# The first block's queries in front of the last key tile, with part of Pool's key work on DVE

## The diff under test

The four prologue units now run on PE in front of the last tile of the keys' stage, in other PSUM banks. ACT squares the QA units out of PSUM, and DVE multiplies all four with the tables straight from PSUM. DVE adds up the two QB units and Pool the two QA units, which it also scales. `qT` is filled before the last tile's keys are turned, and the scores wait for the last keys only at the last pair of key tiles. In the keys' stage DVE multiplies by the gain itself and takes one half of the rotated sum of `kb`; Pool no longer makes the gained key table. The query weights are staged with their QA and QB columns first.

```diff
-        self.prologue = [unit(k, 0, t, 0, b) for k, t, b in (
-            ("QA", 0, 7), ("QB", 0, 0), ("QA", 1, 1), ("QB", 1, 2))]
+        self.prologue = [unit(k, 0, t, 0, b, False) for k, t, b in (
+            ("QA", 0, 0), ("QB", 0, 1), ("QA", 1, 2), ("QB", 1, 4))]
...
+    q1 = [xr[0][:], xr[1][:]]
+    q2 = [mix[:, i, :, :].rearrange("p t c -> p (t c)").bitcast(F32) for i in range(2)]
...
+    tabL = Osb[:, 512:768]
...
@@ SyncE, tiles of the keys' stage
+                if T == 0:
+                    load_tq(0)
+                if T == sq.nt - 2:
+                    sp.wait_ge(s_p3, sq.tile0 + sq.nt - 2)
+                    for i in range(2):
+                        sp.wait_ge(d_hs[i], 16 * ((sq.tile0 + sq.nt) // 4))
+                    load_hq(0)
...
+            for t in range(2):
+                sp.wait_ge(s_qb, 2 * sq.idx + t + 1)
+                turn_q(0, t)
             turn_k(sq.nt - 1)
...
@@ Pool, keys
-            turn(kbf[j][:, 128:640], kt1[j], kt2[j], 8, s_kq)
+            d4 = kbf[j][:, 128:640].rearrange("p (h u d) -> p h u d", h=8, u=2)
+            pool.tensor_tensor(out=d4[:, :, 1, :], in0=halves(kt1[j])[:, :, 1, :], in1=halves(kt2[j])[:, :, 0, :],
+                               op=ALU.add)._wait_ge(own.sem, own.n).then_inc(s_kq, 1)
+            own.up(s_kq)
...
@@ Pool
+        def first_a(sq, x):
+
+            j = x.t
+            c, s_ = q1[j][:, 0:512], q2[j][:, 0:512]
+            pool.wait_ge(s_red, x.n + 1)
+            power(col(C_SSQ + 8 * j, 8), col(C_SSQ + 8 * j, 8), 8, 1.0 / HEAD_DIM, p_st)
+            pool.wait_ge(s_sev, x.u + 1)
+            turn(c, c, s_, 8, s_qf)
+            pool.tensor_tensor(out=qbf[:, j, 0:512].rearrange("p (h d) -> p h d", h=8),
+                               in0=c.rearrange("p (h d) -> p h d", h=8),
                                in1=col(C_SSQ + 8 * j, 8).unsqueeze(2).to_broadcast([128, 8, 64]), op=ALU.mult
                                )._wait_ge(own.sem, own.n).then_inc(s_qf, 1)
             own.up(s_qf)
...
@@ Pool, main loop
-            keys_tables(sq, 0)
             nwo = 0
             for T in range(sq.nt):
-                if T + 1 < sq.nt:
-                    keys_tables(sq, T + 1)
+                if T == sq.nt - 1:
+                    for x in sq.prologue:
+                        if x.kind == "QA":
+                            first_a(sq, x)
                 keys(sq, T)
+                if T == 0:
+                    for t in range(2):
+                        pool.wait_ge(d_tq[t], 16 * (sq.blk0 + 1))
+                        gained(t, tabQ[t])
...
@@ PE, called in front of the last tile of the keys' stage
+        def first_queries(sq):
+
+            if sq.idx == 0:
+                pe.wait_ge(a_wq, 8)
+            pe.wait_ge(s_va, sq.tile0 + sq.nt - 1)
+            for x in sq.prologue:
+                if x.bank == 4:
+                    pe.wait_ge(s_kb, sq.tile0 + sq.nt - 1)
+                for k in range(8):
+                    side(sq, x, k)
...
@@ PE, scores
+            if p == 0 and kb == sq.ni - 1:
+                for t in range(2):
+                    pe.wait_ge(d_kT[t], 16 * ((sq.tile0 + sq.nt) // 2))
...
@@ PE, between the stages
-                pe.wait_ge(d_kT[t], 16 * ((sq.tile0 + sq.nt + 1 - t) // 2))
+                pe.wait_ge(d_kT[t], 16 * ((sq.tile0 + sq.nt) // 2 - 1))
             pe.wait_ge(s_va, sq.tile0 + sq.nt)
             pe.wait_ge(s_vb, sq.tile0 + sq.nt)
             pe.wait_ge(s_kb, sq.tile0 + sq.nt)
             pe.wait_ge(a_wq, 16)
             pe.wait_ge(p_wo, 8)
             pe.wait_ge(p_set, 5)
-            for x in sq.prologue:
-                for k in range(8):
-                    side(sq, x, k)
             pe.wait_ge(s_sev, sq.prologue[-1].u + 1)
+            pe.wait_ge(s_q2, 2 * sq.idx + 2)
...
@@ ScalarE, in front of the copies of the last tile
+                if T == sq.nt - 1:
+                    for x in sq.prologue:
+                        if x.kind == "QA":
+                            act.wait_ge(s_side, x.u + 1)
+                            if x.n:
+                                act.wait_ge(s_red, x.n)
+                            act.activation(out=th[:], in_=bk(x.bank), func=AF.Square).then_inc(s_q2, 1)
...
@@ DVE, keys_a
-            dve.wait_ge(s_gt, gt_count(sq, T))
+            kg = t2[:, 384:512].rearrange("p (h d) -> p h d", h=2)
+            dve.tensor_tensor(out=kg, in0=ka, in1=gqk[:, 1, :].unsqueeze(1).to_broadcast([128, 2, 64]), op=ALU.mult
+                              )._wait_ge(own.sem, own.n).then_inc(v_st, 1)
+            own.up(v_st)
+            dve.wait_ge(d_tk[T % 4], 16 * ((g // 4) + 1))
             for u, c0 in ((0, 0), (1, 64)):
                 ins = dve.tensor_tensor(out=dsc[:, j * 256 + u * 128:j * 256 + (u + 1) * 128
-                                                ].rearrange("p (h d) -> p h d", h=2), in0=ka,
-                                        in1=gt[j][:, c0:c0 + 64].unsqueeze(1).to_broadcast([128, 2, 64]),
+                                                ].rearrange("p (h d) -> p h d", h=2), in0=kg,
...
@@ DVE, keys_b
+            if g >= 2:
+                dve.wait_ge(d_kT[T % 2], 16 * (g // 2))
+            dve.tensor_tensor(out=halves(kbf[j][:, 128:640])[:, :, 0, :], in0=halves(kt1[j])[:, :, 0, :],
+                              in1=halves(kt2[j])[:, :, 1, :], op=ALU.add
+                              )._wait_ge(own.sem, own.n).then_inc(s_kh, 1)
+            own.up(s_kh)
...
@@ DVE
+        def first_queries(sq):
+
+            for x in sq.prologue:
+                j = x.t
+                src = bk(x.bank).rearrange("p (h d) -> p h d", h=8)
+                hs = slice(0, 512) if x.kind == "QA" else slice(512, 1024)
+                c, s_ = q1[j][:, hs], q2[j][:, hs]
+                tab = gt[j][:] if x.kind == "QA" else tabQ[j][:, 128:256]
+                dve.wait_ge(s_gt, 2 * (sq.blk0 + 1))
+                if x.kind == "QA":
+                    dve.wait_ge(s_q2, 2 * sq.idx + j + 1)
+                    if x.n >= 2:
+                        dve.wait_ge(s_qf, 2 * x.n - 2)
+                    dve.tensor_reduce(out=col(C_SSQ + 8 * j, 8), in_=th[:].rearrange("p (h d) -> p h d", h=8),
+                                      axis=AXX, op=ALU.add)._wait_ge(own.sem, own.n).then_inc(s_red, 1)
+                    own.up(s_red)
+                dve.wait_ge(s_side, x.u + 1)
+                dve.tensor_tensor(out=c.rearrange("p (h d) -> p h d", h=8), in0=src,
+                                  in1=tab[:, 0:64].unsqueeze(1).to_broadcast([128, 8, 64]), op=ALU.mult
+                                  )._wait_ge(own.sem, own.n).then_inc(v_st, 1)
+                own.up(v_st)
+                dve.tensor_tensor(out=s_.rearrange("p (h d) -> p h d", h=8), in0=src,
+                                  in1=tab[:, 64:128].unsqueeze(1).to_broadcast([128, 8, 64]), op=ALU.mult
+                                  )._wait_ge(own.sem, own.n).then_inc(s_sev, 1)
+                own.up(s_sev)
+                if x.kind == "QB":
+                    if x.gb:
+                        dve.wait_ge(d_qT[j], 16 * x.gb)
+                    for u in range(2):
+                        ins = dve.tensor_tensor(out=halves(qbf[:, j, 512:1024])[:, :, u, :],
+                                                in0=halves(c)[:, :, u, :], in1=halves(s_)[:, :, 1 - u, :], op=ALU.add)
+                        if u == 0:
+                            ins._wait_ge(own.sem, own.n).then_inc(v_st, 1)
+                            own.up(v_st)
+                        else:
+                            ins.then_inc(s_qb, 1)
+                            own.up(s_qb)
...
@@ DVE, attention
+            if x.sv is not None and x in sq.units[0:3]:
+                dve.wait_ge(s_kq, sq.tile0 + sq.nt)
...
-            for x in sq.prologue:
-                copy_unit(x)
-                next(work, None)
```

More of the change, by code:

```diff
@@ L77, in __init__, with unit @@
         self.unit0 = count["all"]
-        def unit(kind, blk, t, half=0, bank=7):
+        def unit(kind, blk, t, half=0, bank=7, copied=True):
             n = count.get(kind, 0)
@@ L86, in unit @@
             last_in_bank[bank] = x.u
-            if kind in ("QA", "QB", "GA", "GB"):
+            if copied and kind in ("QA", "QB", "GA", "GB"):
                 x.sv = count.get("sv", 0)
@@ L138, in events @@
     def events(self):
-        out = [("unit", x) for x in self.prologue]
+        out = []
         for D in range(self.steps + 2):
@@ L236, in col, with tab_k, halves @@
         return sm[:, c:c + n]
+    def tab_k(sq, T):
+        return tabL if T == sq.nt - 1 else tabK[T % 4]
+    def halves(x):
+        return x.rearrange("p (h u d) -> p h u d", h=8, u=2)
     d_c = sem("d_consts")
@@ L276, in build_program @@
     s_kq = sem("pool_keys")
+    s_kh = sem("dve_kb_half")
+    s_q2 = sem("act_first_qa_squares")
+    s_qb = sem("dve_first_qb")
     s_qk = sem("pe_scores")
@@ L330, in stage @@
                 sp.wait_ge(a_wq, j - 1)
```

(76 more changed lines are left out.)

2 lines of the change are left out of this document (removed).

## The computation

```python
h = rmsnorm(x, g_norm)
qa, ka, va, ga, qb, kb, vb, gb = split(h @ w_in)
qa, ka = axial_rope(rmsnorm(qa), row, col), axial_rope(rmsnorm(ka), row, col)   # 8 and 2 heads of 64
oa = softmax(qa @ ka.T / 8) @ va * silu(ga)                                    # grouped queries
qb, kb = rope(qb, pos), rope(kb, pos)                                          # 4 heads, 2 maps of 64
w = softmax(qb1 @ kb1.T / 8) - lam * softmax(qb2 @ kb2.T / 8)
ob = rmsnorm(w @ vb) * (1 - lam_init) * silu(gb)
y = rmsnorm(x + concat(oa, ob) @ w_out, g_final)
```

## Baseline

| | |
|---|---|
| time, median of 3 runs | 3803.06 us (3796.95 to 3987.69) |
| the profiled execution's own time | 3799.26 us |
| its span, slowest core (core 7) | 3797.7 us (cores: 3785.7 to 3797.7) |
| granted TensorE clock, core 7 | 0.962 of full |
| busy: PE, DVE, ACT, Pool | 3208.2, 1587.1, 3080.1, 1763.2 us |

### Profiler output for the unedited kernel

One profiled execution on the slowest core, in us unless ns is written; L12 is line 12 of the kernel. 1 busy time (PEld: TensorE's weight loads), 2 busy tenths in 40 slices (PEclk: granted clock), 3 DMA queues, 4 the chain that ended last, 5 costly groups with the idle time before them and its releaser, 6 DMA issues.

```text
span 3797.7 us, 101981 instructions; the slowest of 8 cores (3785.7 to 3797.7 us)
## 1 busy us (share of the span) xinstructions
PE 3208.2 (84%) x41472; PEld 1999.1 (53%) x41472; DVE 1587.1 (42%) x3658; ACT 3080.1 (81%) x3542; POOL 1763.2 (46%) x2257
## 2 busy tenths in 40 slices
PE   3679899847799898477799999999999999999986
PEld 1245555523455555233466666666666666656653
DVE  2446666525466665265232333333333233323322
ACT  3278888922688888332799999999999999999995
POOL 3846656447466655387333443334333343233412
PEclk9889999979899999799899999999999999999998
DMA  9712122147122221498011101111011111111001
GB/s 255 210 34 52 46 74 46 43 131 172 34 46 49 65 57 38 116 230 190 10 33 40 41 19 35 41 38 43 19 35 40 39 38 24 35 38 41 19 30 34
DMA packets 318359, 244.81 MB, mean 64 GB/s; under 512 B 253904, under 2 KB 270544, under 8 KB 317776
## 3 DMA queue, kind: packets, MB, share of 16 engines
q1 hardware_dynamic: 317904, 238.29, 25.0%
HBM read 124.46 MB, written 52.95 MB: 47 GB/s over the span
## 4 chain that ended last, share of the span: by engine, by line
PE 53%; ACT 15%; DVE 11%; POOL 10%; issue 5%; DMA 4%; SPq 2%; POOLq 0%; DVEq 0%; ACTq 0%
PE ps L765 17%; ACT R L875 14%; PE ps L786 13%; PE ps L783 11%; PE ps L733 7%; PE ps L737 5%; DVE Osb L995 3%; POOL sm L513 2%; DVE sv L1007 2%; DMA hTq<-R 1%; DVE R L1038 1%; DMA S<-mix 1%; ACT th L885 1%; POOL sm L510 1%; POOL S L530 1%
## 5 line engine op out<-in xcount | busy, mean ns | idle before, releaser
L875 ACT ACTIVATE R<-ps 128x1024 bf16<-128x1024 f32 x3072 | 2862.9, 1070 | 229.8 <-PE ps L765 226.0
L783 PE MATMUL ps<-VA,R 128*128 128x65 bf16 x12288 | 1407.5, 194 | 109.2 <-DVE Osb L995 107.2
L786 PE MATMUL ps<-VB,R 128*128 128x129 bf16 x12288 | 1476.0, 220 | 0.0
L783 PEld LDWEIGHTS ps<-VA,R 128*128 128x128 bf16 x12288 | 1049.5, 97 | 628.8 <-issue 536.6
L786 PEld LDWEIGHTS ps<-VB,R 128*128 128x128 bf16 x12288 | 1105.8, 97 | 143.6 <-issue 0.8
L765 PE MATMUL ps<-R,kT 64*128 64x256 bf16 x12288 | 1035.3, 273 | 148.9 <-DMA R<-qbf 71.6
L510 POOL TENSOR_SCALAR sm<-sm 128x2 f32<-128x2 f32 (+2 forms) x384 | 100.9, 263 | 1496.4 <-DVE dsc L1100 1274.0
L765 PEld LDWEIGHTS ps<-R,kT 64*128 64x128 bf16 x12288 | 438.2, 94 | 442.7 <-issue 269.8
L733 PE MATMUL ps<-wqg_bf,hTq 128*128 128x512 bf16 x2048 | 612.3, 384 | 46.0 <-DMA hTq<-hsc 32.5
L995 DVE COPY Osb<-ps 128x388 f32<-128x388 f32 x256 | 143.8, 562 | 1000.6 <-PE ps L786 1000.5
L1007 DVE COPY sv<-ps 128x512 f32<-128x512 f32 x256 | 177.0, 692 | 615.9 <-PE ps L733 601.9
(11 more groups left out here) (73 smaller groups left out, 2685.5 us busy)
## 6 DMA issues: line engine op xcount, KB each, us to landing
xr<-xs SPq DMA_DIRECT2D x96, 512.0 KB, 5.4
ys<-xr SPq DMA_DIRECT2D x64, 512.0 KB, 3.0
mix<-xs SPq DMA_DIRECT2D x32, 512.0 KB, 4.3
hsc<-hTq SPq DMA_DIRECT2D x64, 256.0 KB, 3.8
hTq<-hsc SPq DMA_DIRECT2D x64, 256.0 KB, 4.3
qbf<-rope SPq DMA_DIRECT2D x64, 128.0 KB, 4.1
VB<-wqg SPq DMA_DIRECT2D x16, 512.0 KB, 5.1
tabQ<-rope SPq DMA_DIRECT2D x64, 128.0 KB, 4.7
```

The lines of the kernel that those rows point to most:

```text
L783: pe.matmul(ps[:, 3072 + qt * 65:3072 + (qt + 1) * 65], lhsT=e[:, ca:ca + 128], rhs=VA[:, tile, ua, 0:65], start=(kb == 0 and kk == 0 and ...
L786: ins = pe.matmul(ps[:, 3202 + qt * 129:3202 + (qt + 1) * 129], lhsT=e[:, cb:cb + 128], rhs=VB[:, tile, i, 0:129], start=False, stop=(kb = ...
L875: ins = act.activation(out=E[g % 4], in_=ps[:, sl * 512:sl * 512 + 1024], func=AF.Exp, scale=0.125)
```

## Expected

Pool was taken to bound the seam (serial rotation) and the keys' stage, with DVE setting the stage's new pace, and ACT the attention. Seams save 87 us and keys' stages 25 us: 3803 - 87 - 25 = 3691 us, range 3660 to 3730.

## On the chip

New time over old: 0.9747, so faster.

The changed kernel takes 3704.2 us (median of 4 runs, 3699.0 to 3744.6) where the kernel before takes 3800.0 us in the same series. The ratio is 0.9747, 95% interval 0.9725 to 0.9769: 2.5% faster. (The ratios, and the times that are given one by one, leave out executions in which one die ran at a lower clock; the 3744.6 us is one.) The profiled execution took 3703.1 us, its span on the slowest core is 3701.6 us, and busy times are PE 3155.6, DVE 1616.4, ACT 3082.9 and Pool 1660.7 us, so Pool lost 103 us of work and DVE gained 29 us.

What follows compares the result with a forecast made beforehand.

Steps and rivals of the forecast that it cites:

- the two stretches: Per sequence, the seam from keys to attention and the keys' stage: 87 us and 25 us to be saved in all.
- The seam between keys and attention: Last key matmul to first scores, mostly Pool's serial rotation of four units: some 32 us less a sequence, counted as 87 us.
- The size of the new seam: From the end of the last key tile but one to the first scores: 16 us estimated.
- The allowance for contention: At the seam, DVE and Pool working together: 29 us a sequence counted instead of some 32 us.
- The place in front of the last tile: Four units stand before the last key tile, so the last keys' transfer hides behind the first scores; not priced separately.
- The keys' stage: Tiles 5.83 us apart on Pool go to about 5.0 us, up to 0.8 us on 64 tiles; 25 us counted, not 50.
- DVE's own time: In the keys' stage DVE gains two operations, an estimated 0.8 us, and sets about 5.0 us a tile.
- The attention stays ACT's: The attention itself is bound by ACT and does not change.
- The named way to miss: DVE and Pool slow each other, tiles keep 5.83 us, a seam saves only 20 us: 3743 us; within 2% had chance 0.08.

## Review

### Why the prediction came out as it did

The change moved the first block's query work (four units of projection, then rotation and transposing transfers) in front of the last key tile, shared its rotation between DVE and Pool, read the block's `hTq` back earlier, and took part of Pool's key work over to DVE. The forecast was 3691 us in a range of 3660 to 3730 us; 3704.2 us was measured. The direction was right, and so were the two stretches that gave the gain. But the new order of the units, on which the forecast leaned, gave nothing, the engine that it named for the new pace does not set it, and both terms were too large.

**The seam between keys and attention was the main term: right, by 9 us too large.** The seam is the time from the end of the last key tile but one to the first scores. The forecast counted 87 us for three seams; they gave 77.8 us of a gain of 97.0 us (mean spans of the cores 3792.8 to 3695.8 us). The main cause of the measured outcome is that DVE works out of PSUM beside Pool: with Pool alone rotating all four units at the same place, the kernel took 3746.7 us and the seams grew by 40.2 us in sum. Pool's part of the critical chain is 9.9 us with the sharing and 24.2 us before. The other half of the gain is that PE starts the units sooner: in the third sequence of core 7 they started 16.6 us into the seam and now start 3.9 us into it. The two differences, 14.3 and 12.7 us, make up 27.0 of the 28.4 us that this seam lost. The forecast put the sooner start down to the new place of the units, and that is answered below.

**The size of the new seam was the step that failed there.** It was estimated at 16 us from the end of the last tile but one to the first scores. It measured 28.2, 20.8 and 21.5 us. Two waits were not in the sum. PE waits about 4 us for `hTq` (3.95 us on one core, 6.63 us in the first sequence), since that read is issued behind the stores and turns of the last tiles. And in the first sequence PE waits for Pool's last piece of output weights and a memset; with that wait moved, the first seam fell to 24.6 us. The allowance for contention (29 instead of 32 us a sequence) was too small for both. The forecast's own terms, 44.6 us and a tile of 4.5 us less 16 us, give 33 us and not the 32 us it wrote; the slip is small beside the misses.

**The place in front of the last tile, on which the forecast leaned, is worth nothing.** The forecast said that the last keys' transfer hides behind the first scores. It does (it is issued at 1733.29 us in the third sequence, the scores start at 1732.92 us), but the chain that sets the seam begins at the first unit, and that starts 3.9 us into the seam in front of the tile and 4.1 us into it behind the tile, on the core compared. With the units put behind the last tile on all engines the kernel took 3705.6 us (ratio 0.9737, interval 0.9718 to 0.9756), which can't be told from the changed kernel. What the change also moved, and the forecast did not price, is the early read of `hTq`: with the units behind the tile, reading it late took the kernel from 3705.6 to 3725.7 us and the seams up by 24.6 us in sum. With the key work back on Pool the seams grew by 8.0 us, since the read is then issued later. Taken back one at a time, the sharing, the early read and the key work are worth 40.2, 24.6 and 8.0 us, 72.8 of the 77.8 us.

**The keys' stage: near in size, wrong in what sets the pace.** The forecast gave 25 us and the stages gave 19.2 us: 16.2 in the third sequence, 4.5 in the second, and the first got 1.5 us longer. With the key work put back on Pool the stages lost 21.5 us again, and the kernel took 3730.7 and 3734.3 us. So Pool did set the pace before. But the forecast had DVE setting the new pace at 5.0 us a tile, and it does not. The tiles of the third stage now stand 5.18 us apart (5.73 before, means of the eight cores), near the forecast, but by luck: two further gain operations on DVE in every tile, 41 us in all, lengthened the stages by only 4.8 us, and DVE idles a quarter of the stage (busy 101.9 of 135 us). In its place stands the feeding of the transposed h. In the chain of work that ended last, SyncE's issuing of transfers, one after another, has 26 to 57% of the third stage, the transfers 12 to 23%, PE 12 to 31% and DVE 4 to 10%, where Pool had 68 to 78% before. That is read from the traces; no run changed the order or the queue of the transfers.

The step that failed is DVE's own time. 5.0 us a tile is about the old distance of 5.83 us less DVE's wait of 1.74 us plus 0.8 us for the new operations; measured are 3.97 us of work a tile (101.9 us for 25.7 tiles). The added operations are 0.29 and 0.42 us, near enough, but the old ones got shorter: DVE's two products of the keys with the table fell from 538 to 288 ns each in the mean, and the scaling of h from 0.91 to 0.75 us. With the key work back on Pool they are long again. The fences are groups by line, of the kernel with the key work back on Pool and then of the changed one (xcount, busy us, mean ns, idle before):

```profile
L1020 DVE TENSOR_TENSOR dsc<-t,S 128x128 f32<-128x128 f32 x38 | 19.4, 553 | 0.7
```

```profile
L1012 DVE TENSOR_TENSOR dsc<-t,qbf 128x128 f32<-128x128 f32 x50 | 12.3, 288 | 0.9
```

The Trainium skill, page "SBUF — State Buffer", section "SBUF: two separate sides", says that DVE and GpSimd lock a pair of ports against each other for a whole instruction when a DVE operation has two SBUF inputs and a GpSimd operation reads SBUF. The traces agree with that. The operation has two SBUF inputs. In the kernel with the key work back on Pool single ones take from 291 to 819 ns: in this pair on core 7 the second starts while Pool's sum runs, and the pair ends at 1727.08 us, 0.14 us after that sum:

```profile
1726.06 1.02 DVE L1020 TENSOR_TENSOR dsc<-t,S 128x128 f32<-128x128 f32 x2
1726.12 0.82 POOL L549 TENSOR_TENSOR S<-sv 128x256 bf16<-128x256 f32 x1
```

In the changed kernel none of the 50 takes longer than 293 ns. DVE's products out of PSUM are 691 and 692 ns in both kernels.

**The attention stays ACT's: right.** It changed by 0.3 us in sum over three sequences.

**The named way to miss,** that DVE and Pool slow each other so that the tiles keep 5.83 us and a seam saves only 20 us, did not come; the tiles of the third stage came 0.55 us closer together, and the seams saved 22, 28 and 28 us.

### What to carry to other kernels

When a change reorders work, shares it between engines and moves a load earlier all at once, price each by itself: here the sharing and the early load made the shorter seam, and the new order, which names the change, can be undone for free. Before counting a piece of work as hidden by moving it, look at when the first link of the chain can start in either order; if its input lands only after the work that it would jump ahead of, nothing is gained. And when the engine that sets the pace is relieved, do not assume that the engine which took the work sets it next: add up the time of all, the queue that issues the transfers too, and read the chain of work that ended last before and after.

### What the runs showed of the hardware

Work taken from Pool came back on DVE nearly for nothing: in the stretches compared DVE did 231 operations, nine a key tile, so 25.7 tiles, in 101.9 us, where it had done 186, seven a tile, 26.6 tiles, in 103.2 us. How long an operation takes depends less on how much Pool works than on what Pool does beside it: with two more gain operations on DVE Pool was busy 79% of 1600 to 1710 us, and the products with the table still took 283 to 293 ns.

A wait of PE can also cost clock. In the changed kernel's third keys' stage the granted clock fell to 0.5 (1.2 GHz) behind some of the waits of about 2 us, and one group of eight matmuls took 3.54 us instead of 1.89 us. The prologue's 32 matmuls took 7.07 us where they followed a key tile without a wait, 8.75 us behind a wait of 3.95 us, 9.82 us behind 6.66 us and 10.03 us behind 11.22 us.

Issuing transfers takes time on the engine that does it. On core 7 SyncE's issues fill 112 of the 135 us of the changed kernel's third keys' stage, 4.3 us a key tile; a transposing transfer of h alone holds it for 1.2 to 2.8 us.
